# Reordering the routing tables and the first tile's rows in a one-core transformer layer

## The edit

On VectorE the tile of an assignment comes from a shift of its integer slot by 7 instead of a comparison with 48 bounds and a sum; the 16 one-hot blocks SLOTS come from one operation. TensorE sums the counts before the ranks. The token table is read out by matmuls of its own, ahead of the weights' table, and the list of experts (TT, TE, TILE_E) is computed behind it. VectorE writes the first tile's indices itself, and GpSimd starts the first gather before it waits for the number of tiles; its memset of XG comes earlier. The first tile's rows are split into the buffers AH and AL (otherwise those of the down product), so the second tile's rows can be turned and split into XH and XL after the first tile's fourth chunk. ScalarE rounds the first three weight chunks before it waits for the routing.

```diff
--- before.py
+++ after.py
@@ -210,7 +210,8 @@
 
         ZERO = at("ZERO", 16, [P, D])
 
-        PAST = at("PAST", 96, [P, NT * TOPK, 48])
+        SLOTI = at("SLOTI", 96, [P, NT * TOPK], I32)
+        TILEI = at("TILEI", 96.5, [P, NT * TOPK], I32)
         INT = at("INT", 99, [P, NT * TOPK, 48])
         WTS = at("WTS", 102, [P, NT * TOPK, 48])
         WHO = at("WHO", 0, [P, NT * TOPK, 3, 48], F32R)
...
@@ -666,18 +667,24 @@
 
             pe.wait_ge(ones_kept, 1)
             pe.wait_ge(mask_ready, 1)
+            for s in range(NT):
+                mm = pe.matmul(PS[:, 5, P:P + E], ONESR[:], MASK[:, s, :], start=(s == 0), stop=(s == NT - 1))
+            mm.then_inc(ranks_done, 1)
             for t in range(NT):
                 for s in range(t + 1):
                     mm = pe.matmul(PS[:, 7, t * E:(t + 1) * E], (SLTR if s == t else ONESR)[:], MASK[:, s, :],
                                    start=(s == 0), stop=(s == t))
-            for s in range(NT):
-                mm = pe.matmul(PS[:, 7, P:P + E], ONESR[:], MASK[:, s, :], start=(s == 0), stop=(s == NT - 1))
             mm.then_inc(ranks_done, 1)
 
 
             pe.wait_ge(slots_placed, 1)
             for n in range(NT * TOPK):
-                mm = pe.matmul(PS[:, 6, 0:144], SLOTS[:, n, :], WHO[:, n].rearrange("p a i -> p (a i)"),
+                mm = pe.matmul(PS[:, 6, 0:48], SLOTS[:, n, :], WHO[:, n, 0, :],
+                               start=(n == 0), stop=(n == NT * TOPK - 1))
+            mm.then_inc(slots_ready, 1)
+            pe.wait_ge(slots_placed, 2)
+            for n in range(NT * TOPK):
+                mm = pe.matmul(PS[:, 7, 0:96], SLOTS[:, n, :], WHO[:, n, 1:3, :].rearrange("p a i -> p (a i)"),
                                start=(n == 0), stop=(n == NT * TOPK - 1))
             mm.then_inc(slots_ready, 1)
 
@@ -689,12 +696,12 @@
                     mm = pe.transpose(PS[:, j // 4, (j % 4) * P:(j % 4 + 1) * P], XG[:, j * P:(j + 1) * P], ID[:])
                 mm.then_inc(rows_turned, 1)
 
-            def gu_chunk(at_chunk, k):
+            def gu_chunk(at_chunk, k, xh=XH, xl=XL):
 
                 pe.wait_ge(lo_done, at_chunk + 1)
                 b = k % BUFS
                 for g in range(4):
-                    for n, (xs, ws) in enumerate(((XH, WH), (XL, WH), (XH, WL))):
+                    for n, (xs, ws) in enumerate(((xh, WH), (xl, WH), (xh, WL))):
                         mm = pe.matmul(PS[:, 2 + g, :], xs[:, k, :], ws[:, b, g * 512:(g + 1) * 512],
                                        start=(k == 0 and n == 0), stop=False, skip_group_check=True)
                 mm.then_inc(pe_chunk, 1)
@@ -732,15 +739,16 @@
                 mm.then_inc(act_turned, 1)
 
             pe.wait_ge(bias_split, 1)
-            pe.wait_ge(tables_ready, 1)
+            pe.wait_ge(tables_ready, 2)
             last_tile = pe.value_load(LAST[0:1, 0:1], min_val=15, max_val=MAX_TILES - 1)
             turn_rows(1)
             pe.wait_ge(xl_ready, 1)
             for k in range(GU):
-                gu_chunk(k, k)
+                gu_chunk(k, k, AH, AL)
+                if k == 3:
+                    turn_rows(2)
             pe.wait_ge(sel_ready, 1)
             gu_bias()
-            turn_rows(2)
             with pe.Fori(0, last_tile) as i:
                 pe.wait_ge(gate_ready, i + 1)
                 pe.wait_ge(up_ready, i + 1)
@@ -891,12 +899,6 @@
             act.activation(EXPJ, LM, ACT.Exp).then_inc(probs_ready, 1)
 
 
-            act.wait_ge(routed, 1)
-            last_tile = act.value_load(LAST[0:1, 0:1], min_val=15, max_val=MAX_TILES - 1)
-            act.wait_ge(h2_out, 16 * NT)
-
-            act.sem_inc(y_kept, 1)
-
             def hi(i, k):
 
                 s = GU + k
@@ -906,6 +908,13 @@
                     act.wait_ge(pe_chunk, i * CHUNKS + (s - BUFS + 1))
                 act.activation(WH[:, b, :], RINGB[:, slot, :], ACT.Copy).then_inc(hi_done, 1)
 
+            act.wait_ge(h2_out, 16 * NT)
+            for s in range(3):
+                hi(0, s - GU)
+            act.wait_ge(routed, 1)
+            last_tile = act.value_load(LAST[0:1, 0:1], min_val=15, max_val=MAX_TILES - 1)
+            act.sem_inc(y_kept, 1)
+
             def sig(n):
                 act.wait_ge(gate_ready, n)
                 act.activation(SG[:], GC[:], ACT.Silu, scale=ALPHA).then_inc(sig_ready, 1)
@@ -915,9 +924,9 @@
                 act.activation(AH[:].rearrange("p j m -> p (j m)"), PSF[:, 0:D], ACT.Copy, scale=1.0 / ALPHA
                                ).then_inc(ah_ready, 1)
 
-            def keep_gathered(n):
+            def keep_gathered(n, dst=XH):
                 act.wait_ge(rows_turned, n)
-                act.activation(XH[:].rearrange("p j m -> p (j m)"), PSF[:, 0:D], ACT.Copy).then_inc(xh_ready, 1)
+                act.activation(dst[:].rearrange("p j m -> p (j m)"), PSF[:, 0:D], ACT.Copy).then_inc(xh_ready, 1)
 
             def keep_y(i):
                 act.wait_ge(pe_chunk, i * CHUNKS + (GU + CHUNKS))
@@ -925,12 +934,12 @@
                 act.wait_ge(weight_ready, i + 1)
                 act.activation(Y[:], PSF[:, 6 * 512:8 * 512], ACT.Copy, scale=WC[:, 0:1]).then_inc(y_kept, 1)
 
-            for s in range(3):
-                hi(0, s - GU)
-            keep_gathered(1)
-            for s in range(3, GU + BUFS):
+            keep_gathered(1, AH)
+            for s in range(3, 8):
                 hi(0, s - GU)
             keep_gathered(2)
+            for s in range(8, GU + BUFS):
+                hi(0, s - GU)
             sig(1)
             with act.Fori(0, last_tile) as i:
                 for k in range(4, 8):
@@ -1231,7 +1240,7 @@
             v.tensor_tensor(WJ[:], EXPJ, SUM4.unsqueeze(2).broadcast_to([P, NT, 8]), ALU.mult)
 
             v.wait_ge(ranks_done, 1)
-            step(v.tensor_copy(CNT, PS[:, 7, P:P + E]))
+            step(v.tensor_copy(CNT, PS[:, 5, P:P + E]))
             step(v.tensor_scalar(TL, CNT, 0.0, None, ALU.is_gt))
             for full in range(1, NT):
                 step(v.scalar_tensor_tensor(out=TL, in0=CNT, scalar=float(full * P), in1=TL, op0=ALU.is_gt, op1=ALU.add))
@@ -1245,6 +1254,7 @@
                 k, n = 1 - k, 2 * n
             tend = TEND[k]
             step(v.tensor_tensor(TSTART, tend, TL, ALU.subtract))
+            v.wait_ge(ranks_done, 2)
             step(v.scalar_tensor_tensor(out=SLOT, in0=TSTART.unsqueeze(1).broadcast_to([P, NT, E]), scalar=float(P),
                                         in1=PS[:, 7, 0:P].rearrange("p (t e) -> p t e", t=NT),
                                         op0=ALU.mult, op1=ALU.add))
@@ -1253,16 +1263,17 @@
 
             NC = NT * TOPK
             sjf = SJ.rearrange("p t j -> p (t j)")
-            step(v.tensor_tensor(PAST[:], sjf.unsqueeze(2).broadcast_to([P, NC, 48]),
-                                 TILEV[:].unsqueeze(1).broadcast_to([P, NC, 48]), ALU.is_ge))
-            step(v.tensor_reduce(TA[:], PAST[:], AX, ALU.add))
+            step(v.tensor_copy(SLOTI[:], sjf))
+            step(v.tensor_scalar(TILEI[:], SLOTI[:], 7, None, ALU.arith_shift_right))
+            step(v.tensor_copy(TA[:], TILEI[:]))
             step(v.scalar_tensor_tensor(out=MA[:], in0=TA[:], scalar=float(-P), in1=sjf, op0=ALU.mult, op1=ALU.add))
             v.tensor_tensor(INT[:], TA[:].unsqueeze(2).broadcast_to([P, NC, 48]),
-                            IOTA[:, 0:48].unsqueeze(1).broadcast_to([P, NC, 48]), ALU.is_equal)
-            for n in range(NC):
-                last = v.tensor_scalar(SLOTS[:, n, :], IOTA[:], MA[:, n:n + 1], None, ALU.is_equal)
-            step(last)
-            v.tensor_tensor(WHO[:, :, 0, :], INT[:], TOKV[:].unsqueeze(2).broadcast_to([P, NC, 48]), ALU.mult)
+                            IOTA[:, 0:48].unsqueeze(1).broadcast_to([P, NC, 48]), ALU.is_equal).then_inc(int_ready, 1)
+            v.tensor_tensor(SLOTS[:], MA[:].unsqueeze(2).broadcast_to([P, NC, P]),
+                            IOTA[:].unsqueeze(1).broadcast_to([P, NC, P]), ALU.is_equal)
+            v.wait_ge(int_ready, 1)
+            v.tensor_tensor(WHO[:, :, 0, :], INT[:], TOKV[:].unsqueeze(2).broadcast_to([P, NC, 48]), ALU.mult
+                            ).then_inc(slots_placed, 1)
             for t in range(NT):
                 last = v.tensor_tensor(WTS[:, t * TOPK:(t + 1) * TOPK, :], INT[:, t * TOPK:(t + 1) * TOPK, :],
                                        WJ[:, t, 0:TOPK].unsqueeze(2).broadcast_to([P, TOPK, 48]), ALU.mult)
@@ -1271,20 +1282,22 @@
             v.tensor_tensor(WHO[:, :, 2, :], WTS[:], WHO[:, :, 1, :].bitcast(F32), ALU.subtract
                             ).then_inc(slots_placed, 1)
 
+            v.wait_ge(slots_ready, 1)
+            v.tensor_scalar(EMPTY[:], PS[:, 6, 0:48], 0.0, float(2 * T), ALU.is_equal, ALU.mult)
+            step(v.tensor_scalar(EROW[:], PS[:, 6, 0:48], 0.0, SPARE[:, 0:1], ALU.is_equal, ALU.mult))
+            step(v.scalar_tensor_tensor(out=TOKF[:, 0, :], in0=PS[:, 6, 0:48], scalar=-1.0, in1=EMPTY[:],
```

(60 more changed lines are left out.)

## The program it belongs to

```python
def moe_ffn(h, w_router, b_router, w_gate_up, b_gate_up, w_down, b_down):
    ...
    logits = jnp.dot(hf, w_router, preferred_element_type=jnp.float32) + b_router.astype(jnp.float32)
    top_logit, top_e = lax.top_k(logits, TOP_K)
    weights = jax.nn.softmax(top_logit, axis=-1).astype(h.dtype)
    ...
    # the assignments are sorted by expert; each expert's rows are padded to whole blocks
    xs = hf[row_tok].reshape(n_blocks, MOE_BLOCK, D)
    def expert_block(args):
        xb, e = args
        gu = xb @ w_gate_up[e] + b_gate_up[e]
        gate = jnp.minimum(gu[:, :D_FF], SWIGLU_LIMIT)
        up = jnp.clip(gu[:, D_FF:], -SWIGLU_LIMIT, SWIGLU_LIMIT)
        act = (up + 1.0) * gate * jax.nn.sigmoid(SWIGLU_ALPHA * gate)
        return act @ w_down[e] + b_down[e]
    ...
    out = jnp.zeros((n_tok, D), h.dtype).at[row_tok].add(ys * row_w[:, None])
```

## The kernel as it stood

| what | us |
|---|---|
| median of 3 runs | 1696.24 (1693.36 to 1700.74) |
| the profiled execution | 1692.15 |
| its span in the profile | 1690.4 |
| TensorE (PE) busy | 1531.4 (91% of the span) |
| VectorE (DVE) busy | 1328.9 (79%) |
| ScalarE (ACT) busy | 988.1 (58%) |
| GpSimd (POOL) busy | 498.7 (29%) |
| TensorE idle before the first gathered rows are turned | 16.82 |
| TensorE idle before the second tile's first chunk | 5.58 |
| one turn of the loop over tiles, from the chain | 35.82 |

### Its profile

The page is one execution under the profiler, slowest core; times in us unless marked ns, Lnnn a source line. Parts: engine busy times, 40 slices in busy tenths (PEclk is TensorE's granted clock), DMA queues, the critical chain, the costliest instruction groups (busy, mean ns, idle before and its releaser), DMA issues.

```text
span 1690.4 us, 19894 instructions
## 1 busy us (share of the span) xinstructions
PE 1531.4 (91%) x6670; PEld 1191.8 (71%) x6670; DVE 1328.9 (79%) x988; ACT 988.1 (58%) x777; POOL 498.7 (29%) x276
## 2 busy tenths in 40 slices
PE   3898888796389999999999999999999999999981
PEld 3564454444278888888888888888888888888871
DVE  5614357665579999899999999998999998899973
ACT  1042323300267777777777777777777777777751
POOL 1000000100213434433434434344334344334432
PEclk9899999897599999999999999999999999999996
DMA  9902113214279999999999999999999999999963
GB/s 384 333 7 75 50 57 121 93 75 174 111 285 332 384 363 380 351 377 387 382 369 365 375 381 380 369 367 360 373 386 378 362 377 353 379 383 372 376 216 124
DMA packets 108625, 497.37 MB, mean 294 GB/s; under 512 B 12748, under 2 KB 22840, under 8 KB 74748
## 3 DMA queue, kind: packets, MB, share of 16 engines
q1 hardware_dynamic: 97976, 468.41, 71.2%
q0 software_dynamic: 10304, 28.33, 7.1%
q10 hardware_dynamic: 324, 0.36, 0.1%
HBM read 481.82 MB, written 24.41 MB: 299 GB/s over the span
## 4 chain that ended last, share of the span: by engine, by line
PE 85%; DVE 7%; DMA 3%; ACT 2%; issue 1%; POOL 1%; POOLq 0%; SPq 0%; DVEq 0%; ACTq 0%
PE PS L698 43%; PE PS L710 21%; PE PS L502 4%; PE PS L656 3%; PE PS L689 2%; PE PS L717 2%; PE PS L731 2%; PE PS L597 2%; PE PS L555 1%; PE PS L508 1%; DMA MBR<-in_w_mod 1%; PE PS L567 1%; DMA X<-in_x 1%; PE PS L724 1%; PE PS L550 1%
## 5 line engine op out<-in xcount | busy, mean ns | idle before, releaser
L1297 DVE TENSOR_TENSOR WL<-RINGB,WH 128x2048 fp32r<-128x2048 f32 x396 | 931.7, 2376 | 119.4 <-ACT WH L907 119.4
L907 ACT ACTIVATE WH<-RINGB 128x2048 fp32r<-128x2048 f32 x396 | 755.9, 1917 | 308.6 <-PE PS L698 209.2
L698 PE MATMUL PS<-WH,XH 128*128 128x512 f32 x1056 | 416.4, 394 | 8.0 <-DVE XL L1317 8.0
L698 PE MATMUL PS<-WL,XH 128*128 128x512 f32 x1056 | 413.4, 391 | 0.0
L698 PE MATMUL PS<-WH,XL 128*128 128x512 f32 x1056 | 412.6, 391 | 0.0
L1455 POOL TENSOR_TENSOR UC<-UC,SG 128x1024 f32<-128x1024 f32 x33 | 141.2, 4280 | 486.4 <-DVE UC L1306 455.9
L698 PEld LDWEIGHTS PS<-WH,XH 128*128 128x128 f32 x1056 | 199.5, 189 | 48.9 <-issue 5.8
L698 PEld LDWEIGHTS PS<-WL,XH 128*128 128x128 f32 x1056 | 199.2, 189 | 42.1
L698 PEld LDWEIGHTS PS<-WH,XL 128*128 128x128 f32 x1056 | 199.5, 189 | 40.7
L710 PE MATMUL PS<-WH,AH 128*128 128x512 f32 x528 | 209.0, 396 | 4.6 <-DVE AL L1311 4.6
L710 PE MATMUL PS<-WH,AL 128*128 128x512 f32 x528 | 206.2, 390 | 0.0
(11 more groups left out here) (248 smaller groups left out, 1347.7 us busy)
## 6 DMA issues: line engine op xcount, KB each, us to landing
RINGB<-in_w_gate_up SPq DMA_DIRECT2D x264, 1024.0 KB, 8.4
RINGB<-in_w_down SPq DMA_DIRECT2D x132, 1024.0 KB, 10.4
WIN<-in_w_in SPq DMA_DIRECT2D x3, 3072.0 KB, 24.7
MBC<-in_w_mod SPq DMA_DIRECT2D x4, 2048.0 KB, 17.3
MBR<-in_w_mod SPq DMA_DIRECT2D x8, 1024.0 KB, 17.2
MB<-in_w_mod SPq DMA_DIRECT2D x8, 1024.0 KB, 5.3
WOUT<-in_w_out SPq DMA_DIRECT2D x1, 4096.0 KB, 12.3
acc<-ZERO POOLq DMA_DIRECT2D x1, 2560.0 KB, 18.4
```

Of the source, the lines that this page charges most:

```text
L698: mm = pe.matmul(PS[:, 2 + g, :], xs[:, k, :], ws[:, b, g * 512:(g + 1) * 512], start=(k == 0 and n == 0), stop=False, skip_group_check=True)
L907: act.activation(WH[:, b, :], RINGB[:, slot, :], ACT.Copy).then_inc(hi_done, 1)
L1297: v.tensor_tensor(WL[:, b, :], RINGB[:, slot, :], WH[:, b, :].bitcast(F32), ALU.subtract).then_inc(lo_done, 1)
```

## Measured

The edit saved 0.89% of the run time.

The changed kernel takes 1680.7 us (median of 4 runs, 1675.39 to 1683.94), the kernel before 1696.5 us beside it (4 runs). The ratio is 0.9911, with an interval from 0.9888 to 0.9933: faster by 0.9%, or 15.8 us.

The account below looks back on a forecast made before the run. TensorE bounds the unchanged main loop; the gain lies between router and second tile. Savings of 14 us and 3.3 us sum to 17.3 us: 1696.2 - 17.3 = 1678.9 us, predicted as 1679 us, between 1673 and 1687 us.

Parts of the forecast that it names:

- the first weight chunk 14 us earlier: Router to first chunk: start near 441.5 us instead of 455.6 us, 4 us from earlier remainders, 10 from idle time.
- the second tile 3.3 us earlier: Before the second tile: TensorE's wait of 5.58 us shrinks to the clip alone, about 3.3 us saved.
- Counts ahead of ranks: After the router's masks: four rank matmuls of 0.87 us lead the ten others, counts about 2 us sooner.
- a shift: Tables on VectorE: a shift in place of compare and reduce saves about 1.4 us.
- one operation for sixteen: Tables on VectorE: one operation of about 2.3 us replaces sixteen that take 3.15 us.
- VectorE as the new bound: Before the first chunk: gather lands near 434 to 437 us; VectorE's expert list, remainders (6.7 us) and split (1.23 us) bound.
- the early token table: On VectorE before the gather: token table ready near 428 us, so the gather lands near 434 to 437 us.
- The feared loss: Loop start: loads meet the gather, splits delay VectorE, empty ring gives all back, 1697 us; chances 0.08 within 0.5%, 0.02 slower.

## Review

### Why the prediction was right, and where a size was off

- **What was forecast and what came.** Forecast were 1679 us and a saving of 17.3 us; measured are 1680.7 us and 15.8 us (the interval of the ratio leaves 11.4 to 19.0 us). The forecast saw two gains: the first weight chunk 14 us earlier, and the second tile 3.3 us earlier behind it. Between the two profiled executions the first chunk came 14.7 us earlier, counted from the router's masks (the start of MASK on VectorE), and the second tile another 1.7 us, 16.4 us together.
- **The main cause is the place of the first gather.** Before the change GpSimd issued it 7.25 us after the tables' end (435.44 to 442.69 us), behind a selector, a memset and two copies of one column, and beside three weight loads of 1 MB; VectorE then idled 10.36 us before the split of the rows. With the gather put back behind GpSimd's other work in the changed kernel, the path from the router's masks to the first chunk was 39.12 us instead of 28.69 us, and the ratio of times to the kernel before 0.9961 instead of 0.9911; with the weight loads held back as well, it was 35.88 us, so 3.2 of those 10.4 us are due to the loads in flight. With only the gather's part put into the kernel before (VectorE writes the index behind its tables, the memset comes earlier, and the gather is issued at once), the path fell from 43.42 to 33.09 us, 10.3 of the 14.7 us gained.
- **The lighter arithmetic was sized well.** Counts ahead of ranks, a shift and one operation for sixteen were put at about 2, 1.4 and 0.9 us; in the changed kernel's chain of waits they are 2.1, 1.4 and 0.95 us. Alone in the kernel before, they brought the issue of the gather 4.4 us forward and shortened the path by 4.7 us, to 38.68 us. This part and the gather's together would give 43.42 - 10.33 - 4.74 = 28.35 us, against 28.69 us with everything.
- **VectorE as the new bound was right.** The forecast had VectorE's three weight remainders begin 4 us sooner and its idle 10 us vanish, so that VectorE and no longer the gather sets the first chunk. Counted from MASK they began at 20.7 us instead of 25.1 us, 4.4 us sooner, and the split of the gathered rows followed them at once. One more operation of 1.75 us on VectorE behind the gather made the path 1.78 us longer.
- **One reason in the forecast's chain gave room and no time.** It let the early token table, ahead of the weights and the expert list, bring the gather early enough. With the tables in their old order, and only the gather issued at once behind them, VectorE already had no gap, though by 0.1 us only; with everything changed the rows are ready 2.6 us before VectorE is free. VectorE owes all of these tables before its remainders in either order, and no gain of their order shows: the sum of the two parts leaves -0.3 us for the reordering together with ScalarE's earlier rounding. In the changed kernel the reordering also brought VectorE a wait of 1.04 us for the token table's read-out, and the earlier rounding cut the gap before the remainders from 1.82 to 0.72 us. With 0.1 us of room the gather would have held back most of those 1.1 us in the old order (an estimate from these rows). No run put back the old order, or the late rounding, alone, so what each is worth by itself stays open.
- **The size that was off is the second tile's.** The forecast of 3.3 us let TensorE's wait of 5.58 us shrink to the clip alone (VectorE's limits on the first tile's gate and up values), that is, to about 2.3 us. In the trace a remainder still ran 0.7 us into the wait (from 474.78 to 475.49 us), the clip's two operations of 1.2 us each took VectorE to 477.75 us, and TensorE began at 478.10 us: 3.32 us idle. The turn of the rows (0.9 us), which used to hide part of the wait, now lies among the first tile's chunks, so the gain is the fall of the idle time alone, 2.26 us. With the second split put back the distance between the tiles was 32.29 us against 30.08 us, 2.2 us at the same granted clock. Between the two profiled executions it was 1.7 us, as the clock in the first 6 us was 0.57 before and 0.50 after.
- **The feared loss did not come.** The forecast's way to the other side was an empty ring of weight chunks at the start of the loop. One turn of the loop takes 35.82 us before and after. From the second tile to the last tile's down product the lead grew by 0.3 us; then the last 48 matmuls took 13.94 us at a granted clock of 0.79 instead of 12.50 us at 0.89. In the profiled executions of the six kernels of the experiments they took 12.54 us (at 0.89) to 13.90 us (at 0.79), and the two kernels that differ from the one before in the gather's place alone and in the arithmetic alone took 12.54 and 13.80 us, so this is scatter of the clock and not the change's doing. It is a further 1.4 us by which the profiled execution gained less.

### What to carry to other kernels

When a stage is a chain over several engines, look at which of them waits for a transfer while another does bookkeeping: the transfer's start belongs ahead of everything that it does not need, and ahead of large loads that share its engines. Once the transfer is covered, count what the engine ahead of the consumer still owes. Here reordering among VectorE's own tables, together with ScalarE's earlier rounding, gave no time that shows, shortening them gave all of its 4.4 us, and work added there cost all of its 1.75 us.

### What the runs showed of the hardware

- **A gather beside bulk loads takes twice as long in flight.** From the end of its DMA_INDIRECT operation on GpSimd to the turn of the rows it was 3.2 us (8 x 128 columns turned at 441.10 us, operation 436.11 + 1.80 us) in the changed kernel, 3.3 us in the kernel before with only the gather's part of the change, and 3.1 us in the changed kernel with a late gather and the weight loads held back; it was 6.3 us in the kernel before (451.25 - 442.69 - 2.25) and 6.3 us in the changed kernel with the gather put back behind GpSimd's other work (448.59 - 439.32 - 2.98), both with 1 MB weight loads in flight. The Trainium skill, in "DMA: Bandwidth & Descriptors", section "Rules for kernel authors", says of two transfers to the two halves of the partitions that they use the same DMA engines, and if they come from two issuing engines, their rings interleaved packet by packet; the trace agrees, with 6.3 us against 3.2 us.
- **GpSimd's small operations last as long as VectorE's large ones beside them.** In the kernel before, each of two copies of 128x1 took 2.26 us while VectorE computed remainders of 2.29 us each, and the next copy of an index took 0.18 us (at 453.29 us), where VectorE was idle. The gather's own operation took 1.11 us in the kernel before with only the gather's part of the change, where it began while VectorE was idle, and 2.98 us beside the remainders, in the changed kernel with the gather put back behind GpSimd's other work. The Trainium skill, in "SBUF — State Buffer", section "SBUF: two separate sides", describes an exclusive lock on a port that GpSimd shares with VectorE, held for a whole instruction, among others when VectorE reads two SBUF inputs and GpSimd's instruction reads SBUF; the trace agrees, with 2.26 us against 0.18 us. Both copies lay on the path: letting VectorE write the index itself (0.15 us) took one of them out, and issuing the gather ahead of the other took out the second.
- **The clock behind the routing stage.** In the kernel before the granted clock was 0.50 (the lower level, 1.2 GHz) from 412 to 455 us, where TensorE was busy for 8.8 of 43 us. It stayed at 0.50 in the whole of the first 6 us of the first tile's matmuls in the changed kernel, while the average over these 6 us was 0.57 in the kernel before and 0.75 in the kernel before with the lighter arithmetic alone. The matmuls of 512 columns followed each other every 0.43 us at the lower level and every 0.23 us at the upper one. The distance between the first two tiles was 31.79 us at 0.57 and 30.82 us at 0.75 with the same code there; of the difference of 1.0 us the clock accounts for about all (0.18 of 6 us is 1.1 us of work at full clock).
